# A depthwise convolution moved from full-array diagonal matmuls to 64x64 blocks in four quadrants of TensorE

## The diff under test

The diagonal matrix of a tap is cut to its two 64x64 blocks, held as a [128, 64] tile (a folded identity times the weights). Channel tiles are taken in pairs (j, j+1). For each tap four matmuls of 64 rows by 64 columns are issued, one in each quadrant of TensorE. In the first tile the upper rows go to the upper output partitions and the lower to the lower; in the second tile rows 0 to 63 write partitions 64 to 127 and the other way round, for which the host exchanges the halves of that tile's columns in `w_in` and in the convolution weights. There are four sets of diagonals, half as wide, in the same space. VectorE builds four sets ahead of the convolution and two after the first pair; ScalarE evicts both banks of a pair, token tile by token tile.

```diff
--- before.py
+++ after.py
@@ -1,4 +1,5 @@
 import contextlib
+import itertools
 import numpy as np
 import concourse.bass as bass
 import concourse.mybir as mybir
@@ -189,6 +190,7 @@
         sclT = A.take(48, F32, 64).rearrange("p (i k v) -> p i k v", i=3, k=8)
         gatT = A.take(48, F32, 64).rearrange("p (i k v) -> p i k v", i=3, k=8)
         scT = A.take(16, BF16, 64)
+        fold = A.take(64, BF16, 64)
         SLOT, NSLOT = 8192, 4
         slot_off = []
         for i in range(NSLOT):
@@ -342,7 +344,7 @@
                 self.Ss = [[MM.take(512, F32) for _ in range(2)] for _ in seqs]
                 self.SM = MM.take(2 * 4 * NCK * 8, F32).rearrange("p (d k c h) -> p d k c h", d=2, k=4, c=NCK)
                 MM_ph = MM.off
-                self.diag = [MM.take(9 * 128, BF16).rearrange("p (t f) -> p t f", t=9) for _ in range(2)]
+                self.diag = [MM.take(9 * 64, BF16, 64).rearrange("p (t f) -> p t f", t=9) for _ in range(4)]
                 MM.off = MM_ph
                 self.T_eL = [MM.take(512, F32).rearrange("p (h t) -> p h t", h=4) for _ in range(2)]
                 self.T_scr = [MM.take(512, BF16).rearrange("p (h t) -> p h t", h=4) for _ in range(2)]
@@ -691,19 +693,31 @@
                         ins = acc(f8(bk[:, k_ * n8:(k_ + 1) * n8]), [(L_, M.dtah[:, :, cl]), (L_, M.dtal[:, :, cl])])
                     ins.then_inc(*inc("f_cum", M.w, g, d))
 
+            def conv_pair(M, g, j, tl):
+
+                bks = [M.rows(begin("cv", M.w, g, j + n, tl)) for n in range(2)]
+                for ti, (ky, kx) in enumerate(M.taps):
+                    for n in range(2):
+                        for r in range(2):
+                            rows = slice(64 * r, 64 * r + 64)
+                            o = 64 * (r ^ n)
+                            ins = e.matmul(bks[n][o:o + 64], M.diag[(j + n) % 4][rows, ti, :],
+                                           M.pad_at(g, j + n, tl, ky - 1, kx - 1)[rows],
+                                           start=(ti == 0), stop=(ti == len(M.taps) - 1), tile_position=(64 * r, o))
+                ins.then_inc(*inc("f_cv", M.w, g, j, tl))
+
             def ssd(M, g):
                 w, NCK, NTL = M.w, M.NCK, M.NTL
                 if g > 0:
                     ssd_cum(M, g)
                     ssd_project(M, g, [(j, tl) for j in range(M.ahead, 6) for tl in range(NTL)])
                     e.wait_ge(*at("pad0", w, g))
-                for j in range(6):
-                    e.wait_ge(*at("pad", w, g, j, NTL - 1))
-                    e.wait_ge(*at("diag", w, g, j))
+                for j in range(0, 6, 2):
+                    for jj in (j, j + 1):
+                        e.wait_ge(*at("pad", w, g, jj, NTL - 1))
+                        e.wait_ge(*at("diag", w, g, jj))
                     for tl in range(NTL):
-                        bk = begin("cv", w, g, j, tl)
-                        acc(M.rows(bk), [(M.diag[j % 2][:, ti, :], M.pad_at(g, j, tl, ky - 1, kx - 1))
-                                         for ti, (ky, kx) in enumerate(M.taps)]).then_inc(*inc("f_cv", w, g, j, tl))
+                        conv_pair(M, g, j, tl)
                 e.wait_ge(*slots.landed(("Z", w, g)))
                 sZ = slots.of(("Z", w, g), 8, 512)
                 for c in range(NCK):
@@ -1021,12 +1035,12 @@
                 if g > 0:
                     ssd_cum(M, g)
                     ssd_pad(M, g, [(j, tl) for j in range(M.ahead, 6) for tl in range(NTL)])
-                for j in range(6):
+                for p, tl, n in itertools.product(range(3), range(NTL), range(2)):
+                    j = 2 * p + n
                     ci = M.conv_channel(g, j)
-                    for tl in range(NTL):
-                        e.wait_ge(*at("f_cv", w, g, j, tl))
-                        e.activation(M.xc(j)[:, tl * 512:(tl + 1) * 512], banks.of("cv", w, g, j, tl), AF.Silu,
-                                     bias=colsB[:, 108 + ci:109 + ci]).then_inc(*inc("xc", w, g, j, tl))
+                    e.wait_ge(*at("f_cv", w, g, 2 * p, tl))
+                    e.activation(M.xc(j)[:, tl * 512:(tl + 1) * 512], banks.of("cv", w, g, j, tl), AF.Silu,
+                                 bias=colsB[:, 108 + ci:109 + ci]).then_inc(*inc("xc", w, g, j, tl))
                 for c in range(NCK):
                     e.wait_ge(*at("f_bz", w, g, c))
                     e.activation(M.zs(g, c), f256(banks.of("bz", w, g, c)), AF.Silu).then_inc(*inc("zs", w, g, c))
@@ -1336,10 +1350,12 @@
             def ssd_diag(M, g, j):
                 ci, nt = M.conv_channel(g, j), len(M.taps)
                 o = (M.taps[0][0] * 3 + M.taps[0][1]) * 12 + ci
-                if j >= 2:
-                    e.wait_ge(*at("f_cv", M.w, g, j - 2, M.NTL - 1))
-                e.tensor_tensor(M.diag[j % 2][:, 0:nt, :], identB.unsqueeze(1).to_broadcast([128, nt, 128]),
-                                colsB[:, o:o + (nt - 1) * 12 + 1:12].unsqueeze(2).to_broadcast([128, nt, 128]), ALU.mult) \
+                if j >= 4:
+                    e.wait_ge(*at("f_cv", M.w, g, 0, M.NTL - 1))
+                if (M.w, g, j) == (0, 0, 0):
+                    e.wait_ge(*at("fold"))
+                e.tensor_tensor(M.diag[j % 4][:, 0:nt, :], fold.unsqueeze(1).to_broadcast([128, nt, 64]),
+                                colsB[:, o:o + (nt - 1) * 12 + 1:12].unsqueeze(2).to_broadcast([128, nt, 64]), ALU.mult) \
                     .then_inc(*inc("diag", M.w, g, j))
 
             def ssd_cum(M, g):
@@ -1359,9 +1375,9 @@
                     ssd_cum(M, g)
                     e.wait_ge(*at("ssq", w, g - 1, NCK - 1))
                     ssd_border(M, g)
-                    ssd_diag(M, g, 0)
-                    ssd_diag(M, g, 1)
-                for j in range(2, 6):
+                    for j in range(4):
+                        ssd_diag(M, g, j)
+                for j in range(4, 6):
                     ssd_diag(M, g, j)
                 for c in range(0, NCK, 2):
                     e.wait_ge(*at("f_xt0", w, g, c))
@@ -1473,7 +1489,9 @@
                             norm_scale(2, 1)
 
             e.wait_ge(*at("consts", 3))
-            e.tensor_copy(cstb, cst)
+            e.tensor_copy(cstb, cst).then_inc(*inc("cstb"))
+            e.wait_ge(*at("cstb"))
+            e.tensor_tensor(fold, identB[:, 0:64], identB[:, 64:128], ALU.add).then_inc(*inc("fold"))
             e.wait_ge(*at("f_rt"))
             bk = banks.of("rt")
             e.tensor_copy(cols[:, 0:120], bk[:, 0:120])
@@ -1546,8 +1564,8 @@
                         if h < 4:
                             gla_front(M, h, s)
                 e.wait_ge(*at("f_ot", w, 3, NCK // 2 - 1))
-                ssd_diag(M, 0, 0)
-                ssd_diag(M, 0, 1)
+                for j in range(4):
+                    ssd_diag(M, 0, j)
                 outproj_gla(M)
                 for g in range(2):
                     ssd(M, g)
@@ -1726,12 +1744,17 @@
     xp = f(inputs["x_prompt"])
     xs = f(inputs["x_sample"])
     consts = host_consts()
+    w_in, conv_w = f(inputs["w_in"][0]).copy(), f(inputs["conv_w"][0]).reshape(9, 12, 128).copy()
+    for ci in (1, 3, 5, 7, 10, 11):
+        tile = w_in[:, 4128 + ci * 128:4256 + ci * 128]
+        tile[:] = np.concatenate([tile[:, 64:], tile[:, :64]], axis=1)
+        conv_w[:, ci] = np.concatenate([conv_w[:, ci, 64:], conv_w[:, ci, :64]], axis=1)
     shared = {
         "consts": consts,
         "w_mod": f(inputs["w_mod"][0]),
         "ffn1_w_in": f(inputs["ffn1_w_in"][0]), "ffn1_w_out": f(inputs["ffn1_w_out"][0]),
         "ffn2_w_in": f(inputs["ffn2_w_in"][0]), "ffn2_w_out": f(inputs["ffn2_w_out"][0]),
-        "w_in": f(inputs["w_in"][0]), "w_out": f(inputs["w_out"][0]),
+        "w_in": w_in, "w_out": f(inputs["w_out"][0]),
         "gla_w_a2": f(inputs["gla_w_a2"][0]), "gla_b_a": f(inputs["gla_b_a"][0]),
         "gla_norm_w": f(inputs["gla_norm_w"][0]).reshape(1, 256),
         "dt_bias": f(inputs["dt_bias"][0]).reshape(1, 32),
@@ -1749,7 +1772,7 @@
             f(inputs["norm_mix"][0]).reshape(8, 128),
             f(inputs["norm_ffn2"][0]).reshape(8, 128),
             f(inputs["final_norm"]).reshape(8, 128),
-            f(inputs["conv_w"][0]).reshape(108, 128),
+            conv_w.reshape(108, 128),
             f(inputs["conv_b"][0]).reshape(12, 128),
         ], axis=0)
         m = dict(shared)
```

## The program it belongs to

```python
SSD_CONV_DIM = SSD_INNER + 2 * SSD_BC      # 1024 + 2 * 256 channels, 12 tiles of 128
CONV_K = 3; GRID_W = 64

def _dwconv_grid(u, w, bias, rows):
    # depthwise 3x3 on a (rows, l//rows) grid; a plain sequence is one row
    b, l, ch = u.shape
    grid = u.reshape(b, rows, l // rows, ch)
    out = lax.conv_general_dilated(grid, w[:, :, None, :], (1, 1), 'SAME',
                                   dimension_numbers=('NHWC', 'HWIO', 'NHWC'),
                                   feature_group_count=ch)
    return out.reshape(b, l, ch) + bias

def _mixer(h, lw, gla_h0, ssd_h0, rows):
    q, k, v, r, af, ab, z, xbc, dtf, dtb = jnp.split(h @ lw['w_in'], split_idx, axis=-1)
    ...
    xbc = jax.nn.silu(_dwconv_grid(xbc, lw['conv_w'], lw['conv_b'], rows))
    xs, bm, cm = jnp.split(xbc, [SSD_INNER, SSD_INNER + SSD_BC], axis=-1)
    ...
    y_f, ss_f = _ssd_scan(xs, dt_f, a_f, bm, cm, ssd_h0[:, 0])
    ...
    y = _rmsnorm(y.reshape(b, l, SSD_INNER) * jax.nn.silu(z), lw['ssd_norm_w'])
```

## Baseline

| | |
|---|---|
| time, median of 3 runs | 1599.21 us (1596.06 to 1707.05) |
| span of the profiled execution, slowest core | 1596.1 us (cores 1581.4 to 1596.1) |
| PE (TensorE matmul) busy | 1384.4 us, 87% |
| PEld (weight load) busy | 728.0 us, 46% |
| DVE (VectorE) busy | 661.7 us, 41% |
| ACT (ScalarE) busy | 645.5 us, 40% |
| POOL (GpSimd) busy | 205.4 us, 13% |
| mean granted TensorE clock, core 2 | 0.965 |
| chain that ended last | PE 69%, DVE 9%, ACT 8%, issue 7%, DMA 5% |

### Profiler output for the unedited kernel

One profiled execution on the slowest core, in us unless ns is written; L12 is line 12 of the kernel. 1 busy time (PEld: TensorE's weight loads), 2 busy tenths in 40 slices (PEclk: granted clock), 3 DMA queues, 4 the chain that ended last, 5 costly groups with the idle time before them and its releaser, 6 DMA issues.

```text
span 1596.1 us, 25572 instructions; the slowest of 8 cores (1581.4 to 1596.1 us)
## 1 busy us (share of the span) xinstructions
PE 1384.4 (87%) x8729; PEld 728.0 (46%) x8866; DVE 661.7 (41%) x1314; ACT 645.5 (40%) x1460; POOL 205.4 (13%) x202
## 2 busy tenths in 40 slices
PE   4689999999977888697888997897668999999996
PEld 3344444444433444544444445545443444444444
DVE  2411211111467565756665427826845221211134
ACT  2811111100566457536676237646637111110035
POOL 1110111111112131111111004004000000000100
PEclk9899999999989999899999999999989999999998
DMA  9938766695375972353333522011204444334503
GB/s 239 151 43 118 98 91 94 85 119 57 26 87 80 134 109 46 51 67 47 47 47 53 67 40 41 2 28 25 31 1 54 53 53 54 45 33 41 55 1 159
DMA packets 186706, 106.61 MB, mean 67 GB/s; under 512 B 77629, under 2 KB 183382, under 8 KB 186582
## 3 DMA queue, kind: packets, MB, share of 16 engines
q0 software_dynamic: 172320, 85.24, 43.3%
q1 hardware_dynamic: 14262, 19.73, 3.8%
HBM read 179.70 MB, written 10.49 MB: 119 GB/s over the span
## 4 chain that ended last, share of the span: by engine, by line
PE 69%; DVE 9%; ACT 8%; issue 7%; DMA 5%; SPq 0%; DVEq 0%; POOL 0%; ACTq 0%; POOLq 0%
PE PS L497 63%; DVE SB L1396 2%; DMA SB<-ffn_w_in 2%; ACT SB L1048 2%; DVE SB L1435 1%; DMA SB<-xin 1%; DVE SB L1407 1%; DMA SB<-w_mod 1%; PE PS L513 1%; PE PS L780 1%; ACT SB L914 1%; DMA y<-SB 1%; DVE SB L1185 1%; ACT SB L982 1%; ACT SB L1154 1%
## 5 line engine op out<-in xcount | busy, mean ns | idle before, releaser
L497 PE MATMUL PS<-SB 128*128 128x512 bf16 (+4 forms) x5956 | 1131.6, 346 | 70.9 <-DVE SB L1455 14.7
L497 PEld LDWEIGHTS PS<-SB 128*128 128x128 bf16 x6068 | 533.4, 99 | 643.2 <-issue 96.8
L1198 DVE TENSOR_TENSOR SB<-SB,PS 128x512 bf16<-128x512 f32 x132 | 90.4, 687 | 370.4 <-PE PS L497 362.0
L940 ACT ACTIVATE SB<-PS 128x512 f32<-128x512 f32 x132 | 78.5, 597 | 375.1 <-PE PS L497 375.1
L1191 DVE SCALAR_TENSOR_TENSOR SB<-PS,SB 128x512 f32<-128x512 f32 x96 | 71.6, 750 | 212.5 <-PE PS L497 212.5
L914 ACT ACTIVATE SB<-SB 128x512 bf16<-128x512 f32 x96 | 53.1, 618 | 162.7 <-DVE SB L1191 162.7
L1048 ACT ACTIVATE SB<-PS,SB 128x128 f32<-128x128 f32 x384 | 108.0, 376 | 24.7 <-DVE SB L1435 18.8
L1570 POOL DMA_DIRECT2D SB<-ffn_w_in x44 | 38.7, 885 | 466.8 <-PE PS L497 364.1
L1435 DVE TENSOR_TENSOR SB<-SB 128x512 bf16<-128x512 f32 x96 | 66.5, 703 | 22.0 <-ACT SB L1048 21.8
L1185 DVE TENSOR_TENSOR SB<-SB 128x512 f32<-128x512 f32 x96 | 60.8, 686 | 27.4 <-ACT SB L920 27.1
L1570 POOL DMA_DIRECT2D SB<-w_in x52 | 46.2, 897 | 192.4 <-PE PS L497 192.4
(11 more groups left out here) (152 smaller groups left out, 1145.7 us busy)
## 6 DMA issues: line engine op xcount, KB each, us to landing
SB<-ffn_w_in POOLq DMA_DIRECT2D x44, 512.0 KB, 8.7
SB<-w_mod POOLq DMA_DIRECT2D x18, 1024.0 KB, 16.0
SB<-ffn_w_out POOLq DMA_DIRECT2D x16, 704.0 KB, 8.0
SB<-w_in POOLq DMA_DIRECT2D x16, 512.0 KB, 8.5
SB<-w_in POOLq DMA_DIRECT2D x8, 1024.0 KB, 10.6
SB<-w_out POOLq DMA_DIRECT2D x8, 1024.0 KB, 9.7
SB<-xin SPq DMA_DIRECT2D x12, 512.0 KB, 19.3
SB<-w_in POOLq DMA_DIRECT2D x24, 256.0 KB, 6.8
```

Source lines behind the costliest of these rows:

```text
L497: ins = e.matmul(out, lhsT, rhs, start=(i == 0), stop=(i == last))
L940: e.activation(tmp[n % 3], banks.of("g", i, b, jj, t), AF.Silu).then_inc(*inc("sgt", i, b, jj, t))
L1198: e.tensor_tensor(actT[:, 2 * b + jj, t * 512:(t + 1) * 512], tmp[n % 3], banks.of("u", i, b, jj, t), ALU.mult).then_inc(*inc("actT", i, b ...
```

## Expected

TensorE was taken to bound the sample's convolution, ScalarE the prompts' after the change: minus 23.5 us plus 3.2 of starts leaves minus 20.3, the prompts give 3; 1599 less 23 is 1576 us, range 1568 to 1594.

## On the chip

The edit saved 1.6% of the run time.

The changed kernel takes 1572.7 us (median, 1571.0 to 1651.44) where the kernel before takes 1599.72 us in the same comparison: ratio 0.9835, 95% interval 0.9807 to 0.9863, so 26 us less (22 to 31). The highest times of both kernels, and the times over 1610 us of two kernels of the experiments (1676.11; 1745.73 and 1718.21), come from executions in a slower state (1651.44: four cores at a granted clock of 0.90 to 0.92) and are not compared.

A forecast was written before the change was run, and what follows sets the result against it.

The forecast's parts named there:

- the convolution is all on TensorE's path: Sample's convolution: TensorE never waits; twenty-four tiles of 1.96 us make 47.1 us, all on the path setting the end.
- The evictions and diagonals fit under: Sample's convolution: two evictions (1.37 us) and halved diagonals fit under the 1.96 us of two tiles; minus 23.5 us.
- a quarter of the starts isn't hidden, 30 ns per round, 3.2 us: Sample's convolution: of 116 ns of starts per round a quarter stays exposed, 30 ns in 108 rounds, costing 3.2 us.
- the prompts' stages give 1.5 us each: Two short-sequence convolutions: quadrants done in 2 us, then ScalarE's evictions hold the path; 1.5 us saved each, 3 in all.
- The way to the other side that the prediction named, quadrants that don't overlap: Convolution rounds: matmuls sharing rows or output columns take two matmul times, about 1610 us with exposed loads; wholly serial 1650.
- The exposed weight loads of about 100 ns per round: Convolution rounds, part of the slower case: weight loads for a quadrant still streaming are exposed, about 100 ns per round of 108.

## Looking back

### Why the prediction was right in its sum and wrong in two of its terms

In this part a round is the matmuls of one tap for a pair of channel tiles, and a stage runs from the first matmul of a convolution to the first transpose behind the first Z projection.

**The main cause.** The time fell because four 64x64 matmuls in four different quadrants of TensorE stream their 512 columns at the same time. In the sample's convolution two channel tiles now take one round of 221 ns per tap in place of two matmuls of 218 ns, and with TensorE on the path throughout, the stage fell from 25.30 to 13.65 us, twice: 23.3 of the 24.3 us that the four convolution stages gave. The kernel as a whole went from 1599.72 to 1572.7 us (ratio 0.9835, interval 0.9807 to 0.9863); 24.3 us lies in that interval of 22 to 31. The granted clock was 1.00 in the stage before and after.

**It is the quadrants, and nothing else of the change.** With full-array matmuls in the new pair order, the halved diagonals built ahead and the new evictions all kept, the stage went back to 25.28 us. With four 64x64 matmuls per tap, but both tiles in the same two quadrants, it took 25.41 us and the kernel 1601.72 and 1604.79 us, against 1598.83 for the kernel before beside them. With the two matmuls of one tile left out of each round it stayed at 13.64 us, so the other two take nothing from the four. So the exchange of halves is what carries the change: a block-diagonal matrix alone fills only the quadrants (0,0) and (64,64), and the second tile has to be mirrored to reach the two others.

**The step "the convolution is all on TensorE's path" held.** Before the change nine matmuls of 218 ns per tile and no wait in between; after it ScalarE takes 1.27 us for two banks that come every 1.96 us, and waits. The evictions and diagonals fit under, as forecast.

**The step "a quarter of the starts isn't hidden, 30 ns per round, 3.2 us" failed.** The prediction took the 29 ns between small load and matmul pairs in the scan as a possible price of four starts per round. The records of the changed kernel show the starts of the first rounds of the sample's convolution (ns from the first weight load, weight loads and matmuls by kind):

```
round 1  load   0   3   6  10    matmul   1   5   8  11
round 2  load  28  31  35  38    matmul 241 245 248 251
round 3  load 243 246 250 253    matmul 464 467 473 476
round 4  load 466 469 475 478    matmul 680 683 688 691
```

The four matmuls of a round start 3 to 6 ns apart, and the weights of the next round are loaded as soon as the present one begins, in all four quadrants. Rounds follow each other by 215 to 240 ns, 221 on average over the convolution, and not by 248. Of the 3.2 us about 0.3 was real (3 ns in each of 108 rounds), and the sample gained 23.3 us where 20.3 was forecast. The Trainium skill, "TensorE: Matmul & The Clock Gate", section "Part 3: Packing small matmuls — row/col tiling", models a pack as the time of one matmul plus about 4 ns for each further tile; the trace agrees, with 3 to 6 ns. The same section of the Trainium skill says in one place that a weight load overlaps matmuls in flight only where the row group differs, and in another that one for the background weight buffer is also pulled ahead. Here loads for both row groups lie at 28 to 38 ns, under matmuls of the same row groups: the first does not hold for this kernel, the second fits it.

**The step "the prompts' stages give 1.5 us each" failed.** They gave 0.43 and 0.53 us. In the kernel before TensorE took 4.76 us for that convolution, close to the 4.5 us assumed; the miss lies elsewhere. The prediction named the right holder of the path, ScalarE's six evictions and the transposes that wait for the last of them, but left out what stands in front of them: the SiLU table load of 1.28 us, which begins only when the first bank is ready. Load and evictions together end 5.8 us after the first matmul (564.39 to 570.21 us), and TensorE, through its nine rounds in 2.7 us, waits for them. The trace of before had shown it:

```profile
566.68 1.28 ACT L1028 ACT_TABLE_LOAD   x1 [15.06 <-PE PS L497]
...
572.37 0.39 PE L716 MATMUL PS<-SB 128*128 128x128 bf16 x4
```

The evictions between the two ended at 571.60 us, so there was only 0.8 us between the last eviction and the transposes to be gained. Of that the changed kernel leaves 0.25 us between the two (570.21 to 570.46), and its load begins 0.94 us behind the first matmul, where before it began after 0.8. About the 0.43 us measured is left. With the table loaded 14 us earlier the first stage took 4.79 us in place of 6.06, which is the 1.28 us of the load. In the second stage the same edit gave only 0.24 us (5.95 to 5.71), as ScalarE copies the last padded inputs until 0.6 us behind the first matmul and the load can't lie before that: there the copies stand in the path too. The Trainium skill, "ScalarE: Activation LUTs", section "What ACT_TABLE_LOAD costs", gives about 1283 ns for the load; the trace agrees with 1.28 us. The same section of the Trainium skill adds about 1380 ns for a drain, which the trace does not show: the first eviction starts 0.02 us behind the load (566.61 to 566.63 us).

**The two misses nearly cancelled, which is luck.** The forecast gain was 20.3 us in the sample and 3 us in the prompts, 23.3; the stages gave 23.3 and 0.96, 24.3. The sample's gain was forecast 3.0 us too low and the prompts' 2.0 us too high. The forecast time of 1576 us was 3.3 us too high, inside the range of 1568 to 1594; 1 us of that comes from the two terms, and the rest lies within the spread of the slowest core.

**The way to the other side that the prediction named, quadrants that don't overlap, is refuted for different quadrants and confirmed for equal ones.** It forecast a round of two matmul times for matmuls that share the same 64 rows or the same output columns. In the changed kernel each matmul of a round shares its rows with one other and its output columns with another, and the round takes 221 ns. Only where both tiles sit in the same two quadrants does it take two matmul times (438 ns, 25.41 us a stage). The exposed weight loads of about 100 ns per round show in no run.

### What to carry to other kernels

- A depthwise convolution as full-array matmuls of a diagonal matrix leaves two quadrants of TensorE with nothing but zeros. Mirror every second tile's halves, in a layout that is free to choose (here columns of a weight and the kernel's taps, on the host), and two tiles pass in the time of one (221 ns in place of two times 218); halving the blocks without the mirror gave nothing (25.41 us a stage against 25.30).
- When TensorE's share of a short stage is cut, add up what the evicting engine does from its first wait on, its table load included: here that sum, and not the engine that got faster, set the new end of the prompts' stages.

### What the runs showed of the hardware that was not expected

- Two row halves wrote the same PSUM bank at once, in different partitions, without a delay: in a round of only one tile's two matmuls, both into one bank, the two start 3 to 4 ns apart and the round is the same 221 ns as with four. The Trainium skill, "TensorEngine Tiling (Array Packing)", section "Restrictions and Gotchas", says that different row tiles cannot access one bank simultaneously; in this kernel they do, so the measurement differs for writes to different partitions of a bank.
- A change between full-array and quadrant matmuls costs about 0.09 us each way: the first round of the sample's convolution starts 309 ns behind the last full matmul, and the next full matmul 309 ns behind the last round, where with full-array matmuls throughout both distances are 216 ns. The first weight load behind a change isn't hidden either: it begins 305 to 308 ns behind the last matmul or round. The Trainium skill, "TensorEngine Tiling (Array Packing)", section "Tiling Modes", says that a change of mode drains the engine. The trace agrees, with that small number, though a drain and the one exposed load can't be told apart in it.
- Quadrant weight loads are recorded with 102 to 107 ns against 98 ns for a 128x128 load (in the kernel with full-array matmuls), though they hold a quarter of the weights. Behind the first round of each of the sample's stages all of them lie under matmuls.
